# The first layer of a two-block transformer in another order: attention first, retention head by head, the convolution spread and finished last

## The chip, the cores and the metric

The kernel runs on one core of one Trainium2 chip. Its time is the device time of one execution in microseconds (us). The core's engines run their own instruction queues in program order and meet through semaphores: PE (TensorE, matmuls), DVE (VectorE), ACT (ScalarE), POOL (GpSimd) and SP (SyncE, which issues most DMAs).

## The reference

256 tokens of width 1024 in float32 go through two layers of a first block, and then two layers of a second block with product-key experts. The change touches the first block alone. One of its layers, cut:

```python
def hybrid_layer(x, ...):
    h = rms_norm(x, norm_g)
    z = h @ w_in                       # 1024 x 14848
    (c_glu, c_gate, r_q, r_k, r_v, r_gate, a_q, a_k, a_v, a_gate, g_logit) = jnp.split(z, offsets, axis=-1)
    y_conv = conv_module(c_glu, c_gate, ...) @ w_conv_out
    y_ret = retention_branch(r_q, r_k, r_v, r_gate, ...) @ w_ret_out      # 4 heads, 2048 x 1024
    y_attn = window_attention_branch(a_q, a_k, a_v, a_gate, ...) @ w_attn_out   # 16 heads
    g = jax.nn.sigmoid(g_logit + b_gate).reshape(B, S, N_BRANCH, D)
    merged = g[:, :, 0] * y_conv + g[:, :, 1] * y_ret + g[:, :, 2] * y_attn
    return x + merged @ w_out
```

conv_module forms a * sigmoid(b) from the two halves of c_glu, convolves each of 1024 channels over the tokens with 31 taps, normalises every token over the channels, and applies two silu gates. Retention rotates q and k, multiplies q k^T by a decay (forward and backward in one 256 x 256 matrix here), applies it to v, normalises each head and gates it. Attention normalises and rotates q and k, and takes a softmax over a window of 128 tokens to either side, with a sink.

## The kernel before, in words

`first_layer` is one body that a loop runs twice. All large products are made from **units**: 78 pieces of weight of 128 x 2048 floats (1 MB), in the order that `plan_first` writes out by hand. SP loads each unit into one of two raw buffers (L343) once the unit two places earlier has been converted. ACT copies it to `w_hi` in the fp32r format (L558, `heads`), DVE subtracts to get `w_lo` (L725, `rests`), and PE makes three products, hi hi, hi lo and lo hi, into a PSUM slot. Three buffers of `w_hi` and `w_lo` let the conversion run up to two units ahead. A **wide unit** (layout B, L408) gives 256 output columns, transposed; two **half units** (layout A, L431) give 512 output columns for all tokens, in two slots. PSUM has four slots for units (`psA`) and four small banks (`psS`).

The plan is a list of steps, and every engine walks through the whole list in order. A step with units has PE's matmuls, ACT's `heads` for the units up to one behind the next step's first, DVE's `rests` for the same units, DVE's wait for `unit_done`, and DVE's read-out of the slot. Steps of kind T have small matmuls or vector work of their own:

- glu_b, glu_a, cgate: the convolution's input and its gate; aq, akv, agate: attention's query, key and value, gate; tq, tk: their transposes; rq, rk, rv, rgate: retention's; g0, g1, g2: the gates of the three branches; out0, out1, out2: the products with w_conv_out, w_ret_out, w_attn_out, each added to `merged`; final: the product with w_out.
- `taps` (L779) are 248 instructions of DVE, 31 taps for each of 8 channel tiles. A quota of them is issued at the end of each step with units between glu_b 1 and conv_mean, in proportion to the units passed. conv_mean (PE sums all channels, L463) waits for the last tap; conv_centre, conv_var and conv_scale (L893 to L908) follow, and end with `a_hi`, `a_lo`, the input of out0.
- attn_start and attn_probs issue PE's scores of a pair of heads, DVE's mask and maximum (L917, L920), ACT's exponentials (L647), PE's transposes (L490) and ACT's copies of them. attn_values has PE's product with the values (L500) and DVE's scaling (L940). attn_act transposes the result and casts it to hi and lo.
- decays and ret_scores make the decayed scores of a head (L951, L961), ret_values the product with v, then the head's normalisation (L968 to L982, with POOL's rstd), ret_out its transposes and casts. merge_act does the same for `merged`.

From unit 28 to 75 SP loads, ahead of every second unit, a tile `ada` for the second block, and DVE multiplies it by a row (L718, 24 instructions, behind a rest).

The order of steps before: glu_b and glu_a (8 units), cgate (4), aq, akv, agate (10), rq and rk of all heads (8), conv_mean, conv_centre, g0, conv_var, conv_scale, g0, attn_start, out0; then eight pairs attn_probs, two half units, attn_values, the units being out0, rv (4 chunks), g2; attn_act, out2, decays; then rgate 0 to 3 and g1 with the heads' ret_scores, ret_values and ret_out between them; out1 (8 units), merge_act, final. Retention's q, k, v and gate are kept for all four heads.

Of the kernel before, what the change touches and what calls it, by code (L numbers as in the profile page):

```python
# [19 lines left out]
ACT = mybir.ActivationFunctionType  # L20
# [34 lines left out]
def plan_first():  # L55

    pl, src = Plan(), []

    def half_units(w, c0, rows=(0,)):

        for r0 in rows:
            for h in (0, 1):
                src.append((w, r0 + h * 512, c0, "A"))

    def wide_unit(w, c0):

        src.append((w, 0, c0, "B"))

    for j in range(4):
        wide_unit("w_in", GLU_B + 256 * j)  # L70
        pl.add("glu_b", "B", j, 1, 1)
        wide_unit("w_in", GLU_A + 256 * j)
        pl.add("glu_a", "B", j, 1, 1)
    for j in range(4):
        wide_unit("w_in", CGATE + 256 * j)
        pl.add("cgate", "B", j, 1, 1)
    half_units("w_in", AQ)
    pl.add("aq", "A", 0, 2, 2)
    half_units("w_in", AQ + CH)
    pl.add("aq", "A", 1, 2, 2)  # L80
    half_units("w_in", AK)
    pl.add("akv", "A", 0, 2, 2)
    pl.add("tq", "T", 0)
    half_units("w_in", AG)
    pl.add("agate", "A", 0, 2, 2)
    pl.add("tq", "T", 1)
    half_units("w_in", AG + CH)
    pl.add("agate", "A", 1, 2, 2)
    pl.add("tk", "T", 0)
    for h in range(4):  # L90
        wide_unit("w_in", RQ + 256 * h)
        pl.add("rq", "B", h, 1, 1)
        wide_unit("w_in", RK + 256 * h)
        pl.add("rk", "B", h, 1, 1)
    pl.add("conv_mean", "T")
    pl.add("conv_centre", "T")

    half_units("w_in", GL)
    pl.add("g0", "A", 0, 2, 2)
    pl.add("conv_var", "T")  # L100
    pl.add("conv_scale", "T")
    half_units("w_in", GL + CH)
    pl.add("g0", "A", 1, 2, 2)
    pl.add("attn_start", "T")
    half_units("w_conv_out", 0)
    pl.add("out0", "A", 0, 2, 2)
    between = ([("w_conv_out", CH, "out0", 1)] + [("w_in", RV + CH * c, "rv", c) for c in range(4)] +
               [("w_in", GL + 2048 + CH * c, "g2", c) for c in range(2)])
    for pair in range(8):
        pl.add("attn_probs", "T", pair)  # L110
        if pair < len(between):
            w, c0, name, c = between[pair]
            half_units(w, c0)
            pl.add(name, "A", c, 2, 2)
        pl.add("attn_values", "T", pair, slots=1)
    pl.add("attn_act", "T")
    for c in range(2):
        half_units("w_attn_out", CH * c)
        pl.add("out2", "A", c, 2, 2)
    pl.add("decays", "T")  # L120

    def rgate(c):
        half_units("w_in", RG + CH * c)
        pl.add("rgate", "A", c, 2, 2)

    rgate(0)
    pl.add("ret_scores", "T", 0)
    rgate(1)
    pl.add("ret_values", "T", 0, slots=2)
    pl.add("ret_scores", "T", 1)  # L130
    rgate(2)
    pl.add("ret_out", "T", 0)
    pl.add("ret_values", "T", 1, slots=2)
    pl.add("ret_scores", "T", 2)
    rgate(3)
    pl.add("ret_out", "T", 1)
    pl.add("ret_values", "T", 2, slots=2)
    pl.add("ret_scores", "T", 3)
    for c in range(2):
        half_units("w_in", GL + 1024 + CH * c)  # L140
        pl.add("g1", "A", c, 2, 2)
    pl.add("ret_out", "T", 2)
    pl.add("ret_values", "T", 3, slots=2)
    pl.add("ret_out", "T", 3)
    for c in range(2):
        half_units("w_ret_out", CH * c, (0, 1024))
        pl.add("out1", "A", c, 4, 2)
    pl.add("merge_act", "T")
    for c in range(2):
        half_units("w_out", CH * c)  # L150
        pl.add("final", "A", c, 2, 2)
    assert len(src) == pl.units
    return pl, src
# [84 lines left out]
def first_layer(nc, env, l, inp):  # L238
# [18 lines left out]
    ones = pb("f_ones", [P, P], offset=pb.at[0])  # L257
# [6 lines left out]
    conv_at = pb.at[0]  # L264
# [5 lines left out]
    rv = pb("f_rv", [P, NT, 2048], offset=conv_at)  # L270
    pt = pb("f_pt", [P, 2, CH], offset=conv_at + 16384)
# [6 lines left out]
    rg = pb("f_rg", [P, NT, 2048], offset=attn_at)  # L278
    rqT = pb("f_rqT", [P, KT, T])
    rkT = pb("f_rkT", [P, KT, T])  # L280
    assert pb.at[0] <= nc.sbuf_usable_end, (pb.at[0], nc.sbuf_usable_end)

    dec = pb("f_dec", [P, 2, CH], offset=conv_at + 16384)
    rog = pb("f_rog", [P, NT, CH], offset=conv_at + 20480)
# [5 lines left out]
    qn = rqT[:, :, :].rearrange("p (t j b) n -> p t j (b n)", t=NT, j=2)  # L290
    kd = rkT[:, 0:4, :].rearrange("p (t b) n -> p t (b n)", t=NT)
# [4 lines left out]
    with ExitStack() as cx:  # L296
# [5 lines left out]
            s_ready s_masked s_negmax s_exp s_sink pt_ready pt_read o_ready m_add  # L302
# [12 lines left out]
        for name, count in (("norm", 4), ("tq0", 2), ("tq1", 2), ("tk", 2), ("conv", 2)):  # L315
            small[name] = m
            m += count
        m_attention = m
        small_after = {}
        for name, count in (("attn_act", 4), ("rs0", 1), ("rs1", 1), ("ro0", 2), ("rs2", 1), ("ro1", 2), ("rs3", 1), ("ro2", 2), ("ro3", 2),  # L320
                            ("merge_act", 4)):
            small_after[name] = m
            m += count
# [9 lines left out]
        with nc.Block() as block:  # L333

            @block.sync
            def _(sp):
# [8 lines left out]
                sp.dma_start(BG[:, :], bias_of(0)).then_inc(S["in_bg"], 16)  # L345
# [24 lines left out]
            def _(pe):  # L370
# [9 lines left out]
                def transposes(first, src, waits=None):  # L380

                    for b in range(4):
                        bank = small_bank(first + b)
                        if waits:
                            waits(b)
# [10 lines left out]
                for s in steps:  # L396
# [14 lines left out]
                    elif kind == "A":  # L411
# [4 lines left out]
                        elif name == "out1":  # L416
                            pe.wait_ge(S["small_read"], small["ro3"] + 2)
                        elif name == "final":
                            pe.wait_ge(S["small_read"], small["merge_act"] + 4)
                        own = name in ("out0", "out2", "final")  # L420
                        for v in range(s["nu"]):
# [3 lines left out]
                            xh, xl = (a_hi, a_lo) if own or (name == "out1" and v < 2) else (h_hi, h_lo)  # L425
# [31 lines left out]
                    elif name in ("conv_mean", "conv_var"):  # L457

                        i = int(name == "conv_var")
                        bank = small_bank(small["conv"] + i)  # L460
                        pe.wait_ge(S[("conv_y", "conv_sq")[i]], 1)
                        for kt in range(KT):
                            last = nc.tensor.matmul(bank[:, 0:T], ones[:, :], (cy, tmpx8)[i][:, kt, :], start=kt == 0, stop=kt == KT - 1)  # L463
# [45 lines left out]
                    elif name == "merge_act":  # L509
                        pe.wait_ge(S["m_done"], 4)  # L510
                        transposes(small["merge_act"], merged)
                    elif name == "ret_scores":
                        bank = small_bank(small[f"rs{j}"])
                        for jt in range(2):
                            for k in range(2):
                                last = nc.tensor.matmul(bank[:, jt * T:(jt + 1) * T], rkT[:, 2 * j + k, jt * P:(jt + 1) * P],
                                                        rqT[:, 2 * j + k, :], start=k == 0, stop=k == 1)
                        last.then_inc(S["small_ready"], 1)
                    elif name == "ret_values":
                        pe.wait_ge(S["acc_read"], n - 2)  # L520
                        pe.wait_ge(S["small_read"], small[f"rs{j}"] + 1)
                        for t in range(NT):
                            for jt in range(2):
                                last = nc.tensor.matmul(psA[:, (n + t) % 4, :], dec[:, j % 2, jt * T + t * P:jt * T + (t + 1) * P],
                                                        rv[:, jt, j * CH:(j + 1) * CH], start=jt == 0, stop=jt == 1)
# [22 lines left out]
            def _(act):  # L548
# [37 lines left out]
                for s in steps:  # L586
# [7 lines left out]
                    elif name in ("agate", "rgate"):  # L594
                        if name == "rgate" and j == 0:
                            act.wait_ge(S["m_add"], 4)
# [10 lines left out]
                    elif name in ("g0", "g1", "g2"):  # L607
# [4 lines left out]
                        if j == 1 and name != "g1":  # L612

                            act.dma_start(BG[:, :], bias_of(2 if name == "g0" else 1)).then_inc(S["in_bg"], 16)
# [3 lines left out]
                    elif name == "conv_scale":  # L618
# [14 lines left out]
                    elif name == "rv":  # L633
                        act.wait_ge(S["unit_done"], s["u"] + s["nu"])
                        act.wait_ge(S["act_lo"], 1)
                        for t in range(NT):

                            act.wait_ge(S["acc_read"], n + t)
                            nc.scalar.activation(rv[:, t, j * CH:(j + 1) * CH], psA[:, (n + t) % 4, :], ACT.Copy).then_inc(S["acc_read"], 1)
# [26 lines left out]
                    elif name == "merge_act":  # L666
                        cast_heads(small["merge_act"], a_hi, 4)
# [10 lines left out]
                    elif name == "ret_out":  # L678
                        cast_heads(small[f"ro{j}"], (a_hi if j < 2 else h_hi)[:, 4 * (j % 2):4 * (j % 2) + 4, :], 2)

            @block.gpsimd
            def _(pool):
# [8 lines left out]
                nc.gpsimd.memset(ones[:, :], 1.0 / D).then_inc(S["const_ready"], 1)  # L691
# [14 lines left out]
            def _(dve):  # L706
# [23 lines left out]
                casts = [1]  # L730
# [34 lines left out]
                def taps(upto):  # L765
                    for i in range(tap_next[0], min(upto, taps_total)):
# [5 lines left out]
                        if k == 0:  # L772
                            if f == 0:
                                dve.wait_ge(S["const_ready"], 3)
# [11 lines left out]
                u_tap0, u_tap1 = by[("glu_b", 1)]["u"], by[("conv_mean", 0)]["u"]  # L786
                bc8 = lambda ap: ap.rearrange("p (o n) -> p o n", o=1).to_broadcast([P, KT, T])
# [1522 lines left out]
```

## Time and profile before

| | us |
|---|---|
| median of 3 runs | 3386.2 |
| lowest and highest | 3382.99, 3386.82 |
| the profiled execution | 3387.57 |
| its span, first to last instruction | 3385.8 |
| PE busy in it | 2969.2 (88%) |
| DVE busy | 2337.0 (69%) |
| ACT busy | 1481.5 (44%) |
| POOL busy | 438.9 (13%) |

Busy shares are means over the whole span. A line of the profile is known by its engine, line and tiles (out<-in). Matmuls overlap, so the duration of one is longer than the distance from start to start. A wait is idle time of an engine, put down to what ended it.

### The profile page before, as it was taken

How to read it: one execution, taken by the hardware profiler on the slowest of the kernel's cores; microseconds unless marked ns; L12 is line 12 of the kernel's file. 1: busy time of each engine (PE TensorE's matmuls, PEld its weight loads, DVE VectorE, ACT ScalarE, POOL GpSimd, SP SyncE). 2: the span in 40 equal slices, each digit the busy share in tenths (PEclk: the TensorE clock that was granted, in tenths of full speed). 3: DMA queues.
4: the chain of work that ended last, by engine and by line, in shares of the span. 5: the costliest groups of instructions: out<-in, count | busy, mean ns of one | idle time of the engine just before them, and what ended most of it. 6: DMA issues, size and time to landing. Idle time of an engine off the chain costs nothing. (4 is left out here: it accounts for less than half of the span.)

```text
span 3385.8 us, 46486 instructions
## 1 busy us (share of the span) xinstructions
PE 2969.2 (88%) x17972; PEld 2637.9 (78%) x17972; DVE 2337.0 (69%) x4103; ACT 1481.5 (44%) x2250; POOL 438.9 (13%) x249
## 2 busy tenths in 40 slices
PE   6887999697699977599889999996779988999998
PEld 5775877586588666499879988885669978998887
DVE  4997676399866746379696666775549688556665
ACT  3333533232254323244574445443334466444554
POOL 0100000000000000089500000000038910000000
PEclk9998999799899998799999999997789999999999
DMA  5443454443345344055416767774235522555654
GB/s 192 149 154 131 187 193 156 176 165 143 112 193 191 158 169 156 27 181 187 131 44 216 235 230 241 257 244 164 75 114 180 186 64 89 187 181 192 205 191 157
DMA packets 128286, 558.91 MB, mean 165 GB/s; under 512 B 15115, under 2 KB 18988, under 8 KB 102572
## 3 DMA queue, kind: packets, MB, share of 16 engines
q1 hardware_dynamic: 127052, 551.14, 47.2%
q10 hardware_dynamic: 1008, 4.72, 0.4%
q8 instruction: 146, 2.39, 0.3%
q14 instruction: 80, 0.66, 0.1%
HBM read 547.37 MB, written 9.49 MB: 164 GB/s over the span
## 5 line engine op out<-in xcount | busy, mean ns | idle before, releaser
L1837 PE MATMUL e_ps<-k_hhi,e_hi 128*128 128x256 f32 x2304 | 651.6, 283 | 29.1 <-POOL e_lo L1822 29.1
L1837 PE MATMUL e_ps<-k_hlo,e_hi 128*128 128x256 f32 x2304 | 647.5, 281 | 0.0
L1837 PE MATMUL e_ps<-k_hhi,e_lo 128*128 128x256 f32 x2304 | 647.1, 281 | 0.0
L2095 DVE TENSOR_TENSOR e_lo<-e_raw,e_hi 128x1024 fp32r<-128x1024 f32 x394 | 483.2, 1226 | 182.9 <-ACT e_hi L1919 179.3
L1919 ACT ACTIVATE e_hi<-e_raw 128x1024 fp32r<-128x1024 f32 x544 | 571.3, 1050 | 27.6 <-DMA e_raw<-down 25.8
L725 DVE TENSOR_TENSOR f_wlo<-f_raw,f_whi 128x2048 fp32r<-128x2048 f32 x156 | 356.0, 2286 | 186.7 <-ACT f_whi L558 186.7
L1837 PEld LDWEIGHTS e_ps<-k_hhi,e_hi 128*128 128x128 f32 x2304 | 436.6, 189 | 29.9 <-POOL e_lo L1822 29.7
L558 ACT ACTIVATE f_whi<-f_raw 128x2048 fp32r<-128x2048 f32 x156 | 296.3, 1911 | 369.0 <-DMA f_raw<-ws 271.1
L1837 PEld LDWEIGHTS e_ps<-k_hlo,e_hi 128*128 128x128 f32 x2304 | 437.0, 190 | 0.0
L1837 PEld LDWEIGHTS e_ps<-k_hhi,e_lo 128*128 128x128 f32 x2304 | 435.3, 189 | 0.0
L1822 POOL TENSOR_TENSOR e_lo<-e_raw,e_hi 128x1024 fp32r<-128x1024 f32 x150 | 384.1, 2577 | 90.1 <-ACT e_hi L1919 89.5
L1871 PE MATMUL e_ps<-e_hi,e_ghi 128*128 128x512 f32 x1024 | 317.2, 391 | 2.3 <-DVE e_glo L2114 2.3
L1871 PE MATMUL e_ps<-e_lo,e_ghi 128*128 128x512 f32 x1024 | 318.3, 392 | 0.0
L1871 PE MATMUL e_ps<-e_hi,e_glo 128*128 128x512 f32 x1024 | 317.8, 392 | 0.0
L431 PE MATMUL f_psA<-f_whi,k_hhi 128*128 128x512 f32 x672 | 271.5, 404 | 36.3 <-DVE f_wlo L725 33.0
L431 PE MATMUL f_psA<-f_wlo,k_hhi 128*128 128x512 f32 x672 | 266.7, 397 | 0.0
L431 PE MATMUL f_psA<-f_whi,k_hlo 128*128 128x512 f32 x672 | 265.5, 395 | 0.0
L1971 ACT ACTIVATE e_ghi<-e_a 128x256 fp32r<-128x256 f32 x256 | 106.9, 417 | 350.7 <-PE e_ps L1871 350.7
L1871 PEld LDWEIGHTS e_ps<-e_hi,e_ghi 128*128 128x128 f32 x1024 | 192.1, 188 | 45.0 <-issue 3.0
L1871 PEld LDWEIGHTS e_ps<-e_hi,e_glo 128*128 128x128 f32 x1024 | 192.3, 188 | 42.8
L1871 PEld LDWEIGHTS e_ps<-e_lo,e_ghi 128*128 128x128 f32 x1024 | 192.4, 188 | 41.1
L408 PE MATMUL f_psA<-k_hhi,f_whi 128*128 128x256 f32 x640 | 182.0, 284 | 34.5 <-DVE f_wlo L725 21.5
(334 smaller groups left out, 5069.3 us busy)
## 6 DMA issues: line engine op xcount, KB each, us to landing
f_raw<-ws SPq DMA_DIRECT2D x156, 1024.0 KB, 5.6
e_raw<-down SPq DMA_DIRECT2D x288, 512.0 KB, 3.6
e_raw<-up SPq DMA_DIRECT2D x256, 512.0 KB, 3.7
f_x<-ada SPq DMA_DIRECT2D x48, 512.0 KB, 3.7
s_raw<-ws SPq DMA_DIRECT2D x24, 1024.0 KB, 4.9
e_ada<-ada SPq DMA_DIRECT2D x48, 512.0 KB, 4.6
f_x<-out SPq DMA_DIRECT2D x4, 1024.0 KB, 6.0
f_const<-consts SPq DMA_DIRECT2D x2, 1104.0 KB, 7.2
```

The lines of the kernel that those rows point to most:

```text
L408: last = nc.tensor.matmul(psA[:, n % 4, f * T:(f + 1) * T], w[:, c:c + P], x[:, kt, :], start=kt == 0 and i == 0, stop=kt == KT - 1 and i ...
L431: last = nc.tensor.matmul(psA[:, (n + t) % 4, :], x[:, kt, ts_], w[:, k * CH:(k + 1) * CH], start=v == 0 and k == 0 and i == 0, stop=v == ...
L558: nc.scalar.activation(w_hi[:, u % NW, :], raw[:, u % NRAW, :], ACT.Copy).then_inc(S["hi_ready"], 1)
L725: V.tensor_tensor(w_lo[:, u % NW, :], raw[:, u % NRAW, :], w_hi[:, u % NW, :].bitcast(F32), ALU.subtract).then_inc(S["lo_ready"], 1)
L1822: nc.gpsimd.tensor_tensor(lo[:, i % RING, :], raw[:, i % RING, :], hi[:, i % RING, :].bitcast(F32), ALU.subtract).then_inc(S["lo_pool"], 1)
L1837: last = nc.tensor.matmul(psD(n), w, h, start=kt == 0 and i == 0, stop=kt == KT - 1 and i == 2)
L1871: last = nc.tensor.matmul(psY(t, c), g[:, b, tok], w[:, r, c * CH:(c + 1) * CH], start=x == 0 and i == 0, stop=x == NE - 1 and i == 2)
L1919: nc.scalar.activation(hi[:, i % RING, :], raw[:, i % RING, :], ACT.Copy).then_inc(S["hi_ready"], 1)
L1971: nc.scalar.activation(g_hi[:, x % 2, :], A[:, x, :], ACT.Copy).then_inc(S["g_hi_ready"], 1)
L2095: V.tensor_tensor(lo[:, i % RING, :], raw[:, i % RING, :], hi[:, i % RING, :].bitcast(F32), ALU.subtract).then_inc(S["lo_dve"], 1)
```

## The change

The plan has the same 78 units in another order. Attention's inputs come right behind glu, and attn_start is followed at once by attn_probs 0. The units between attn_probs and attn_values are now g2 (two half units, pairs 0 and 3), rq and rk of heads 0 and 1 (one wide unit each, pairs 1, 2, 4, 5) and rv of heads 0 and 1 (pairs 6 and 7). Retention follows with q, k, v and gate in two buffers, so heads 2 and 3 make theirs after heads 0 and 1 are through; w_ret_out is split in its two halves of rows, out1a (heads 0 and 1) and out1b (heads 2 and 3). cgate stands beside the last head, conv_mean behind the third cgate, and the rest of the convolution between out1b, g0 and out0 at the end. The taps are spread over the units from glu_b 1 to conv_mean, with a share of 0.4 in the attention pairs. The gate product of the convolution and its casts become steps of their own (conv_gate, conv_cast). The rotary's second product is written back to its PSUM slot. The ones that conv_mean multiplies with are written over the mask after the last mask was read.

The diff, cut:

```diff
     for j in range(4):
-        wide_unit("w_in", GLU_B + 256 * j)
-        pl.add("glu_b", "B", j, 1, 1)
...
+        wide("glu_b", GLU_B, j)
+        wide("glu_a", GLU_A, j)
+    half("aq", "w_in", AQ, 0)
+    half("aq", "w_in", AQ, 1)
+    half("akv", "w_in", AK, 0)
     pl.add("tq", "T", 0)
+    half("agate", "w_in", AG, 0)
     pl.add("tq", "T", 1)
+    half("agate", "w_in", AG, 1)
     pl.add("tk", "T", 0)
+    pl.add("attn_start", "T")
+    for pair in range(8):
+        pl.add("attn_probs", "T", pair)
+        if pair in (0, 3):
+            half("g2", "w_in", GL + 2048, pair // 3)
+        elif pair in (1, 4):
+            wide("rq", RQ, pair // 3)
+        elif pair in (2, 5):
+            wide("rk", RK, pair // 3)
+        else:
+            half("rv", "w_in", RV, pair - 6)
+        pl.add("attn_values", "T", pair, slots=1)
+    pl.add("attn_act", "T")
+    pl.add("decays", "T")
+    half("rgate", "w_in", RG, 0)
+    half("out2", "w_attn_out", 0, 0)
+    pl.add("ret_scores", "T", 0)
+    half("out2", "w_attn_out", 0, 1)
+    pl.add("ret_scores", "T", 1)
+    half("rgate", "w_in", RG, 1)
+    pl.add("ret_values", "T", 0, slots=2)
+    half("g1", "w_in", GL + 1024, 0)
+    pl.add("ret_out", "T", 0)
+    pl.add("ret_values", "T", 1, slots=2)
+    half("g1", "w_in", GL + 1024, 1)
+    pl.add("ret_out", "T", 1)
+    wide("rq", RQ, 2)
+    wide("rk", RK, 2)
+    half("rv", "w_in", RV, 2)
+    half("out1a", "w_ret_out", 0, 0)
+    pl.add("ret_scores", "T", 2)
+    half("rgate", "w_in", RG, 2)
+    pl.add("ret_values", "T", 2, slots=2)
+    half("out1a", "w_ret_out", 0, 1)
+    pl.add("ret_out", "T", 2)
+    wide("rq", RQ, 3)
+    wide("rk", RK, 3)
+    half("rv", "w_in", RV, 3)
+    pl.add("ret_scores", "T", 3)
+    half("rgate", "w_in", RG, 3)
+    pl.add("ret_values", "T", 3, slots=2)
+    wide("cgate", CGATE, 0)
+    wide("cgate", CGATE, 1)
+    pl.add("ret_out", "T", 3)
+    wide("cgate", CGATE, 2)
     pl.add("conv_mean", "T")
+    wide("cgate", CGATE, 3)
     pl.add("conv_centre", "T")
+    half("out1b", "w_ret_out", 0, 0, (1024,))
     pl.add("conv_var", "T")
     pl.add("conv_scale", "T")
+    half("out1b", "w_ret_out", 0, 1, (1024,))
+    pl.add("conv_gate", "T")
+    half("g0", "w_in", GL, 0)
+    pl.add("conv_cast", "T")
+    half("g0", "w_in", GL, 1)
+    half("out0", "w_conv_out", 0, 0)
+    half("out0", "w_conv_out", 0, 1)
+    pl.add("merge_act", "T", 0)
+    pl.add("merge_act", "T", 1)
+    half("final", "w_out", 0, 0)
+    half("final", "w_out", 0, 1)
...
-    ones = pb("f_ones", [P, P], offset=pb.at[0])
+    ones = con["mask"][:, 0:P]
...
-    rv = pb("f_rv", [P, NT, 2048], offset=conv_at)
...
+    rg = pb("f_rg", [P, 2, NT, CH], offset=attn_at)
...
+    rqT = pb("f_rqT", [P, 4, T])
+    rkT = pb("f_rkT", [P, 4, T])
+    rv = pb("f_rv", [P, 2, NT, CH])
...
+                    elif name == "conv_gate":
                         act.wait_ge(S["conv_p"], 1)
+                        act.wait_ge(S["unit_done"], done("out1b", 1))
                         nc.scalar.activation(a_hi[:, :, :], cy[:, :, :], ACT.Copy, scale=0.25).then_inc(S["act_hi"], 1)
...
+                pool.wait_ge(S["s_masked"], 8)
+                nc.gpsimd.memset(ones, 1.0 / D).then_inc(S["ones_ready"], 1)
...
+                u_attn0, u_attn1 = by[("attn_start", 0)]["u"], by[("attn_act", 0)]["u"]
+                tap_share = [0.4 if u_attn0 <= u < u_attn1 else 1.0 for u in range(u_tap0, u_tap1)]
...
+                slot_by_act = {s["n"] + s["ns"] for s in steps if s["name"] == "rv"}
...
+                    if s["ns"] and n in slot_by_act and name != "attn_values":
+                        dve.wait_ge(S["acc_read"], n)
...
-                        own.step(V.tensor_tensor(m1, x, cos, ALU.mult))
-                        V.tensor_tensor(m2, x, sin, ALU.mult).then_inc(S["acc_read"], 1)
-                        dve.wait_ge(S["acc_read"], n + 1)
...
+                        own.step(V.tensor_tensor(dst, x, cos, ALU.mult))
+                        own.link(V.tensor_tensor(x, x, sin, ALU.mult))
+                        own.step(V.tensor_tensor(dst[:, 0, :], dst[:, 0, :], x[:, 1, :], ALU.subtract))
+                        V.tensor_tensor(dst[:, 1, :], dst[:, 1, :], x[:, 0, :], ALU.add).then_inc(S["acc_read"], 1)
...
-                        taps(min(known, taps_total * (s["u"] + s["nu"] - u_tap0) // (u_tap1 - u_tap0)))
+                        taps(min(known, int(taps_total * sum(tap_share[:s["u"] + s["nu"] - u_tap0]) / sum(tap_share))))
```

## Rows read from the trace of the kernel before

**Rows 1.** Window of one pass: length, busy us of each engine, clock, DMA.

```profile
26.00:644.00 618.00, 524.34 (x2808) 445.25 (x2808) 452.01 (x673) 229.28 (x265) 16.03 (x26) 0.94 0.44 164
```

**Rows 2.** Timeline: PE's first matmul of a pass, DVE behind the last.

```profile
46.66 0.58 PE L408 MATMUL f_psA<-k_hhi,f_whi 128*128 128x256 f32 x1 [6.53 <-DVE k_hlo L756]
...
637.50 1.29 DVE L991 TENSOR_TENSOR f_x<-f_psA,f_x 128x512 f32<-128x512 f32 x2 [9.59 <-PE f_psA L431]
```

**Rows 3.** PE's waits, 46 to 638 us: us in total, times, longest.

```profile
PE f_psA L431 <- DVE f_wlo L725: 25.3, 6, 9.0
PE f_psS L463 <- DVE f_cy L779: 16.5, 1, 16.5
PE f_psA L408 <- DVE f_wlo L725: 10.5, 7, 2.1
```

**Rows 4.** Windows of that pass, columns as in Rows 1.

```profile
62.00:269.00 207.00, 163.65 (x1110) 149.55 (x1109) 200.13 (x372) 63.79 (x50) 9.75 (x12) 0.93 0.43 156
310.00:605.00 295.00, 282.16 (x1320) 228.53 (x1320) 197.87 (x245) 126.85 (x178) 4.86 (x8) 0.97 0.48 183
```

**Rows 5.** Timeline of DVE, an aq step: start, us, line, shape.

```profile
129.29 1.27 DVE L830 TENSOR_REDUCE f_stat<-f_tg 128x8 f32<-128x512 f32 x2
...
136.52 7.20 DVE L779 SCALAR_TENSOR_TENSOR f_cy<-f_vpad,f_par,f_cy 128x256 f32<-128x256 f32 x18
```

**Rows 6.** Timeline of DVE: a rotary unit, and the taps after it.

```profile
246.29 0.68 DVE L860 TENSOR_TENSOR f_tg<-f_psA,f_const 128x512 f32<-128x512 f32 x1
...
248.28 3.65 DVE L779 SCALAR_TENSOR_TENSOR f_cy<-f_vpad,f_par,f_cy 128x256 f32<-128x256 f32 x9
```

**Rows 7.** Timeline of DVE over one attention pair, mask to mask.

```profile
399.80 1.23 DVE L917 TENSOR_TENSOR f_tmp<-f_psS,f_const 128x1024 f32<-128x1024 f32 x1 [0.17 <-PE f_psS L473]
...
406.80 2.29 DVE L725 TENSOR_TENSOR f_wlo<-f_raw,f_whi 128x2048 fp32r<-128x2048 f32 x1 [4.32 <-ACT f_whi L558]
409.01 1.22 DVE L718 SCALAR_TENSOR_TENSOR f_x<-f_x 128x1024 f32<-128x1024 f32 x1
410.15 0.08 DVE L718 DVE_READ_ACCUMULATOR f_x<-f_x 128x1 f32 x1
...
413.55 0.15 DVE L932 TENSOR_TENSOR f_stat<-f_stat 128x4 f32<-128x4 f32 x1
...
414.73 1.21 DVE L917 TENSOR_TENSOR f_tmp<-f_psS,f_const 128x1024 f32<-128x1024 f32 x1
```

**Rows 8.** Timeline of DVE: ret_values of a head, to the scores after it.

```profile
487.59 1.29 DVE L968 BATCH_NORM_STATS2 f_stat<-f_psA 128x6 f32<-128x512 f32 x2 [0.75 <-PE f_psA L524]
...
493.69 0.68 DVE L961 SCALAR_TENSOR_TENSOR f_dec<-f_psS,f_dec 128x512 f32<-128x512 f32 x1
```

**Rows 9.** Timeline of ACT: the tanh behind units 6 and 8.

```profile
87.00 0.60 ACT L566 ACTIVATE f_tmp<-f_psA 128x512 f32<-128x512 f32 x1 [2.84 <-PE f_psA L408]
...
97.88 0.60 ACT L566 ACTIVATE f_tmp<-f_psA 128x512 f32<-128x512 f32 x1 [1.58 <-PE f_psA L408]
```

**Rows 10.** Timeline of PE: a pair's first matmul, values, next pair's first.

```profile
400.52 0.48 PE L431 MATMUL f_psA<-f_whi,k_hhi 128*128 128x512 f32 x1
...
411.60 1.89 PE L500 MATMUL f_psA<-f_av,f_pt 128*128 128x64 f32 x16
...
415.34 0.48 PE L431 MATMUL f_psA<-f_whi,k_hhi 128*128 128x512 f32 x1
```

**Rows 11.** Timeline of DVE: the last addition of out1.

```profile
607.74 0.69 DVE L885 TENSOR_TENSOR f_merged<-f_merged,f_tmp 128x512 f32<-128x512 f32 x1
```

**Rows 12.** Timeline of PE: the matmuls of conv_mean and of conv_var.

```profile
268.73 5.65 PE L463 MATMUL f_psS<-f_cy,f_ones 128*128 128x256 f32 x16 [16.52 <-DVE f_cy L779]
...
285.22 3.62 PE L463 MATMUL f_psS<-f_tmp,f_ones 128*128 128x256 f32 x16
```

**Rows 13.** Timeline of DVE and ACT: the chain behind conv_var, its ends.

```profile
288.88 0.42 DVE L896 TENSOR_SCALAR f_rt<-f_psS 128x256 f32<-128x256 f32 x1 [1.44 <-PE f_psS L463]
...
296.68 1.92 ACT L622 ACTIVATE f_tmp<-f_cy 128x2048 f32<-128x2048 f32 x1 [5.55 <-DVE f_cy L901]
```

More of the change, by code:

```diff
@@ L67, in wide_unit, with wide @@
         src.append((w, 0, c0, "B"))
-    for j in range(4):
-        wide_unit("w_in", GLU_B + 256 * j)
-        pl.add("glu_b", "B", j, 1, 1)
[L72 to L82, printed above, removed]
+    def wide(name, c0, j):
+        wide_unit("w_in", c0 + 256 * j)
+        pl.add(name, "B", j, 1, 1)
@@ L109, in plan_first @@
[L109 to L151, printed above, removed]
+    half("out1b", "w_ret_out", 0, 1, (1024,))
[4 more added lines that the diff above has]
+    half("out0", "w_conv_out", 0, 0)
@@ L378, in small_bank, with transposes @@
                     return psS[:, i % 4, :]
-                def transposes(first, src, waits=None):
-                    for b in range(4):
+                def transposes(first, src, banks=range(4)):
+                    for b in banks:
                         bank = small_bank(first + b)
-                        if waits:
-                            waits(b)
                         for kk in range(2):
@@ L415, in _ @@
                             pe.wait_ge(S["small_read"], small["attn_act"] + 4)
-                        elif name == "out1":
+                        elif name == "out1a":
+                            pe.wait_ge(S["small_read"], small["ro1"] + 2)
+                        elif name == "out1b":
                             pe.wait_ge(S["small_read"], small["ro3"] + 2)
                         elif name == "final":
-                            pe.wait_ge(S["small_read"], small["merge_act"] + 4)
-                        own = name in ("out0", "out2", "final")
+                            pe.wait_ge(S["small_read"], small["merge_act1"] + 2)
+                        own = name in ("out0", "out1a", "out1b", "out2", "final")
                         for v in range(s["nu"]):
@@ L424, in _ @@
                             wh, wl = w_hi[:, u % NW, :], w_lo[:, u % NW, :]
-                            xh, xl = (a_hi, a_lo) if own or (name == "out1" and v < 2) else (h_hi, h_lo)
+                            xh, xl = (a_hi, a_lo) if own else (h_hi, h_lo)
                             for t in range(NT):
@@ L462, in _ @@
                         for kt in range(KT):
-                            last = nc.tensor.matmul(bank[:, 0:T], ones[:, :], (cy, tmpx8)[i][:, kt, :], start=kt == 0, stop=kt == KT - 1)
+                            last = nc.tensor.matmul(bank[:, 0:T], ones, (cy, tmpx8)[i][:, kt, :], start=kt == 0, stop=kt == KT - 1)
                         last.then_inc(S["small_ready"], 1)
@@ L873, in _ @@
                             V.tensor_tensor(tg[:, t, j * CH:(j + 1) * CH], A[t], BG[:, j * CH:(j + 1) * CH], ALU.add).then_inc(S["acc_read"], 1)
-                    elif name in ("out0", "out1", "out2"):
+                    elif name in ("out0", "out1a", "out1b", "out2"):
                         for t in range(NT):
```

113 lines of the change are left out of this document (47 added, 66 removed).

## Prediction

> **What bounds the kernel now.** I read the windows first. The first layer runs twice; one pass takes 618 us [rows 1] and the second is alike, so 1236 of 3386 us, and the change touches nothing else. PE's first and last matmul of a pass lie 590.8 us apart (46.66 to 637.5) [rows 2]. Next, PE's waits in this stretch: 52.3 us are for DVE in three lines, 35.8 for f_wlo (the rest, or low half, of a weight unit, L725) and 16.5 for f_cy (the convolution's last tap) [rows 3]; the other seven lines are small. The windows say where: from 62 to 269 us DVE is busy 200 of 207 us and PE 164; from 310 to 605 PE is busy 282 of 295 and DVE 198 [rows 4]. So the first third of the layer is bound by DVE's queue and the rest by PE. All 248 taps lie in the first third.
>
> To cost this I add up DVE's queue. Its prices, from start to start: a rest 2.20 us [rows 7], a tap 0.396 (18 of them in 7.20, less the tail) and the query rows of an aq step 7.2, the wait for POOL's rstd in them [rows 5]; a rotary unit 2.0 [rows 6]; a modulation 1.15, a two-chunk read-out 1.2, an attention read-out 1.2, a mask with its maximum 2.6 [rows 7]; one head's ret_values 6.1 [rows 8]. With these, units 3 to 29 of the kernel before need 27 rests 59.4, taps 98, glu and cgate 5, aq, akv and agate 23, rotary 16: some 202 us, in a stretch in which DVE was busy 200 of 207. So the sum is a ruler for this queue.
>
> **The change, part by part.** PE's work stays: 78 units and the same small steps. A wide unit takes 5.44 us (two in 10.88) [rows 9], a pair of half units 11.1 [rows 10]. Times below count from the layer's first matmul.
>
> (a) Units 0 to 7 (glu). The tap quota falls from 8.9 to 4.8 a unit (248 over 47 whole units and 12 at 0.4). DVE then needs 2.2 + 1.9 + 0.35 = 4.5 us a unit against PE's 5.44. PE binds; unit 6 ended 40.3 us after the first matmul [rows 2, 9], and unit 7 ends at 45.7.
>
> (b) aq, aq, akv, agate, agate. aq's units end at 56.6; DVE starts on them at 57.4 and binds from there: 7.2 + 3.8 of taps, then 4.4 + 7.2 + 3.8, 4.4 + 5.9 + 3.8, and twice 4.4 + 1.2 + 3.8. That is 59.3 us, to 116.7. PE waits some 8 us in it; of the 25.3 us of L431 all but the longest, 9.0, lay here [rows 3].
>
> (c) A new hole. attn_start and attn_probs 0 now stand next to each other, where out0's two units stood between. So PE has nothing while DVE masks pair 0 (2.6), ACT exponentiates (4.32 from mask to rest less a head of 1.9 and the sink terms: 2.0 [rows 7]) and PE transposes (1): the first matmul of g2 comes at 122.5, 7 us of them idle.
>
> (d) The attention pairs. DVE and ACT form a closed loop, each in program order: mask, exponentials, heads of the next units, rests, read-out, values, next mask. A pair of two units turns in 14.93 us (mask to mask), PE's own turn is 14.82 [rows 7, 10]. Pairs of one unit (rq, rk) cut PE's to 9.2, but the loop only to 4.32 + 2.2 + 2.1 + 0.8 + 1.2 + 2.6 = 13.2. Four of these are 52.8; g2's two 15.2 and 18.1 (the first one's second head waits for a PE that has just gone slow); rv's two 12.6 and 11.4 (masks end). The loop starts at 124, so values 7 ends at 234. PE's work in these 110 us is 96.
>
> (e) Units 30 to 60, retention. DVE binds again: 31 rests 68.2; 16 modulations 18.4; 148 taps 58.8; rgate, out2, g1 and ret_out 14.4; scores 2.4; ret_values 24.4; rotary 8.2; out1a 5.5 (a fused product and an addition of 0.69 for each of four chunks [rows 11]); cgate 1.8; casts, decays and the first head behind the decays 10. Together 212.1. I add 7 us for rests whose head comes late, and the last tap falls at 453. PE gets to conv_mean some 10 us earlier: that hole was 16.5. The wait for ret_values' rstd goes, since units lie behind each.
>
> (f) conv_mean to the end. conv_mean 5.3 (5.65 after a wait, 3.62 without one [rows 12]), cgate 5.5, out1b 11.1, conv_var 3.3, out1b 11.1: 489.5. Behind conv_var runs the chain to the end of the tanh, 9.7 us [rows 13], then head 66 1.9 and its rest 2.2, and a read-out of out1b before it: unit 66 starts 4 us late (9.0 before, when the gate products stood there as well). Then conv_gate: from rest 66, rest 67 with a modulation 3.4, read-out 2.7, two products 4.6, cast 1.9, head 68 1.9, rest 2.2 are 16.7 us against 12.6 of g0's first half: 4 us more. g0's second half starts at 510, out0 ends at 545, its read-out, the second half of merge_act and the casts at 553.5, final 22.2 later; with 1.5 us of lower clock after each of three waits, 577.5.
>
> So a layer's matmuls span 577.5 us for 590.8: 13.3 less, both layers 26.6. The cover that is spent: in (c) out0 no longer hides the first mask, and in (d) single units don't hide the loop. Together these take back 21 us of what the taps release.
>
> At nothing: the memset of the ones moves behind the eighth mask on POOL, ahead of retention's rstd, long before conv_mean. ACT's wait for out1b ahead of the cast comes behind conv_p, which is later; heads 68 and 69 are queued behind it, and are in the 16.7. DVE's new wait for ACT's copies of rv comes when DVE is late anyway; uncovered, it would cost 1.2 us twice. The bias loads on ACT's queue and SP's order of ada tiles (from unit 28) stay as they were; 33 of the taps' units now run beside ada tiles.
>
> Not shown by the trace: the rotary's second product goes back into PSUM, and both halves read it there. Nearest rows: PSUM to SBUF 0.68 us for 512 columns, SBUF to SBUF 0.69 [rows 6, 11]. I take no difference; 0.1 us either way for 32 instructions is 3 us a layer. The Trainium skill (Perfetto Trace Analysis, Optimizing Scalar/DVE Operations) gives DVE about 125 ns of access overhead per instruction on PSUM and 60 on SBUF; by that, 24 instructions that newly touch PSUM would cost 1.6 us a layer, an estimate, and the sum would be 3363. The two rows show no such step. The lower clock after a wait costs between 0 and 2.0 us a time [rows 12]; 1.5 leans to the dearer row, as the waits are over 3 us. The 7 us in (e) have the ends 0 and a whole head (1.9) for each of 15 steps, 29; I stay low because a unit has a step of 14 us to land in.
>
> **The rivals.** *Spread taps leave DVE always ahead.* Then the 52.3 us go and (c) comes, 7.5: 45 a layer less, 3387.6 - 90 = 3298. For it: DVE is busy 452 of 618 us [rows 1]. Against: DVE stands idle for 4.32 us in a pair in which it is late [rows 7]; order binds there, not load. The Trainium skill (Perfetto Trace Analysis, Optimization Strategy) says that interleaving regimes with different busiest engines may help; the loop's rows speak against the full gain of it here. Half way (the loop turns at PE's pace, 13 us a layer) is 3335.
>
> *DVE's queue comes to conv_mean still later: slower than before.* conv_mean now stands behind nearly all DVE work, and each wait inside that queue ends up there. In retention ACT's order (tanh, casts, decay, then heads) decides when a rest may start. If each of 15 two-unit steps waits half of the pair's 4.32 us, 32 us take the place of my 7, and a layer is 12 us longer than before: 3387.6 + 24 = 3412. It decides from 1.4 us a step (13.3 + 7 over 15). For it: the pair's row, the same two queues in turn [rows 7]. Against: in retention DVE has taps and read-outs to do while a head is made.
>
> *No change.* (c) to (e) cost 13 us more than summed, for instance by loops of 14.9 in all pairs and a dearer start of (e): within 7 us of 3386.
>
> **How the numbers follow.** The profiled execution took 3387.6 us (span 3385.8); less 26.6 it is 3361.0. The median of the runs lies 1.4 lower, so 3360. Chances: this sum (3330 to 3379) 0.66; the faster rivals 0.10; no change 0.12; slower 0.12. A difference under 0.2% (6.8 us) is hardly told from none. So faster 0.76, same 0.12, slower 0.12. The range is 3330 to 3386: down by the open costs (7 in (e), 3 for PSUM, 4.5 for the clock, twice), up into the unchanged case, with less than 2 in 10 outside.
>
> **What would show it.** PE without waits in the glu units; a hole of 7 to 10 us between tk and the first g2 matmul, ended by ACT's exponentials; single pairs some 13 us apart; a wait of 5 to 15 us at conv_mean for f_cy; two waits of 4 us for f_wlo behind conv_scale and conv_gate; no wait for f_rog. It is wrong if PE waits over 20 us a layer for f_wlo in retention (the slower rival), or if single pairs turn at 9.2 (the faster one).

## The result, and the profile after

The changed kernel took 3369.5 us (median; 3364.4 to 3373.3), the kernel before 3385.5 beside it: ratio 0.995 (95% interval 0.9931 to 0.9968), 16 us or 0.5% faster. The forecast was 3360. The profiled execution after took 3370.0 us (span 3368.3), 17.5 less than the one before.

The two passes of the first layer, as windows (length, busy us of PE, PEld, DVE, ACT, POOL with their instructions, granted clock, DMA share, GB/s), are the lines that answer to [rows 1]:

```profile
26.00:632.00 606.00, 523.99 (x2808) 444.31 (x2808) 457.08 (x681) 228.26 (x265) 16.30 (x29) 0.95 0.45 167
632.00:1246.00 614.00, 526.81 (x2808) 446.41 (x2808) 456.98 (x681) 228.26 (x265) 15.88 (x25) 0.93 0.44 165
```

The work is the same to a few instructions; only the waits differ. PE's waits in the first pass, against [rows 3] (us in total, times, longest):

```profile
PE f_psA L429 <- DVE f_wlo L726: 20.8, 11, 4.3
PE f_psS L462 <- DVE f_cy L780: 9.4, 1, 9.4
...
PE f_psS L472 <- DVE f_tmp L924: 5.6, 2, 4.5
PE f_psS L385 <- DVE f_merged L887: 5.3, 1, 5.3
PE f_psS L385 <- issue: 5.0, 1, 5.0
PE f_psS L489 <- ACT f_tmp L647: 4.7, 4, 2.4
PE f_psA L404 <- DVE f_wlo L726: 3.0, 2, 1.8
```

In the three lines of [rows 3] 52.3 us have become 33.2. But 10 us of new waits stand in L472 (scores) and L489 (transposes of the exponentials), and 5 at attn_act (L385, its releaser not shown; it falls right behind DVE's read-out of the eighth pair). These are the hole at attn_start and the late loop of the attention pairs. PE's wait for f_rog (5.7 us before) is gone. The hole in PE's timeline (start, us, instruction, wait in brackets):

```profile
159.87 1.14 PE L472 MATMUL f_psS<-f_kT,f_qT 64*128 64x256 f32 x8 [1.42 <-ACT f_kT L633]
165.48 2.09 PE L472 MATMUL f_psS<-f_kT,f_qT 64*128 64x256 f32 x8 [4.47 <-DVE f_tmp L924]
169.04 1.97 PE L489 MATMUL f_psS<-f_const,f_tmp 128*128 128x128 f32 x8 [1.47 <-ACT f_tmp L647]
```

It is 7.4 us, ended by ACT's copy of kT, DVE's mask and ACT's exponentials. And a pair of one unit on DVE, mask to mask, against [rows 7]:

```profile
228.31 1.22 DVE L924 TENSOR_TENSOR f_tmp<-f_psS,f_const 128x1024 f32<-128x1024 f32 x1
...
235.29 2.29 DVE L726 TENSOR_TENSOR f_wlo<-f_raw,f_whi 128x2048 fp32r<-128x2048 f32 x1 [4.32 <-ACT f_whi L559]
237.50 0.68 DVE L865 TENSOR_TENSOR f_rqT<-f_psA,f_const 128x512 f32<-128x512 f32 x1
238.10 0.69 DVE L866 TENSOR_TENSOR f_psA<-f_psA,f_const 128x512 f32<-128x512 f32 x1
...
239.49 0.87 DVE L780 SCALAR_TENSOR_TENSOR f_cy<-f_vpad,f_par,f_cy 128x256 f32<-128x256 f32 x2
...
241.46 1.22 DVE L924 TENSOR_TENSOR f_tmp<-f_psS,f_const 128x1024 f32<-128x1024 f32 x1
```

One turn takes 13.15 us with the same idle 4.32 as before. PE's own turn for one unit is 9.5 (below), so here the loop sets the pace, where a pair of two units hid it. PE's first conv_mean matmul, against [rows 12], waits 9.42 for 16.52:

```profile
499.72 2.90 PE L462 MATMUL f_psS<-f_cy,f_const 128*128 128x256 f32 x6 [9.42 <-DVE f_cy L780]
```

### The profile page after: what moved, and what is told of

Same layout as the page of the kernel before. It is cut to its first block and busy times, and to the rows that moved or that the text cites. A ratio compares the mean times of both kernels' runs of the same rounds, so it can differ in the third digit from the quotient of the medians.

```text
span 3368.3 us, 46522 instructions
## 1 busy us (share of the span) xinstructions
PE 2971.8 (88%) x17972; PEld 2635.4 (78%) x17972; DVE 2346.4 (70%) x4119; ACT 1478.5 (44%) x2250; POOL 440.4 (13%) x249
## 5 line engine op out<-in xcount | busy, mean ns | idle before, releaser
L429 PE MATMUL f_psA<-f_whi,k_hhi 128*128 128x512 f32 x608 | 249.6, 411 | 42.8 <-DVE f_wlo L726 42.8
L429 PE MATMUL f_psA<-f_whi,k_hlo 128*128 128x512 f32 x608 | 244.3, 402 | 0.0
L429 PE MATMUL f_psA<-f_wlo,k_hhi 128*128 128x512 f32 x608 | 243.9, 401 | 0.0
L2120 DVE TENSOR_TENSOR e_glo<-e_a,e_ghi 128x256 fp32r<-128x256 f32 x256 | 108.7, 425 | 132.9 <-ACT e_ghi L1977 132.9
```

The lines of the kernel that those rows point to most:

```text
L429: last = nc.tensor.matmul(psA[:, (n + t) % 4, :], x[:, kt, ts_], w[:, k * CH:(k + 1) * CH], start=v == 0 and k == 0 and i == 0, stop=v == ...
L2120: V.tensor_tensor(g_lo[:, x % 2, :], A[:, x, :], g_hi[:, x % 2, :].bitcast(F32), ALU.subtract).then_inc(S["g_lo_ready"], 1)
```

## Experiments

**Where the order costs: the hole and the pairs' loop.** e1 fills the hole, e2 takes ACT's exponentials out of the loop.

```diff
 # e1: plan
-    half("agate", "w_in", AG, 1)
     pl.add("tk", "T", 0)
     pl.add("attn_start", "T")
+    half("agate", "w_in", AG, 1)
 # e2: ACT, attn_probs, ahead of "if j < 7: exps(j + 1)"
+    nxt = steps[steps.index(s) + 1]
+    if nxt["nu"]:
+        heads(nxt["u"] + nxt["nu"] + 1)
```

> The kernel after, with the second agate pair of half units moved behind attn_start (tk and the first scores come before it), so that PE has 11 us of work while pair 0 is masked and exponentiated. The hole in the kernel after is 7.4 us a layer in three waits (1.42, 4.47, 1.47). My theory: DVE is the late engine there, so the mask's 2.6 us now stand in its queue ahead of the unit's rests, and only some 4 us a layer come back: 3369.5 - 8 = 3362. Rival, PE's hole is a plain loss: 15 less, 3355. Rival, DVE's queue sets the time alone: the 7 us turn up as waits for f_wlo at the next units, 3369.

> The kernel after, with one change of ACT's program order: in each attention pair the heads of the next units come before the exponentials of the next pair. My theory (the closed loop mask, exponentials, heads, rests): the exponentials' 2.0 us leave the loop, pairs of one unit turn in 11.2 instead of 13.2 to 13.7 us, and PE's waits inside the pairs (7 to 9 us a layer) fall to 2 to 4: about 5 us a layer, 3360. Rival, DVE's own load (taps and rests) sets the turn: no change, 3369. Rival, the exponentials now come too late for the transposes: slower, 3375 or more.

e1 took 3365.0 us (ratio to before 0.9942, 0.9928 to 0.9955): 4.5 less than the kernel after, between the theory (3362) and the rival in which the waits turn up later (3369), and within what the intervals leave open (they overlap). Its trace says where the rest went: the first g2 matmul comes 6.6 us earlier (164.0 for 170.7), the end of the last values only 2.3 (274.3 for 276.6). PE's waits inside the pairs grow from 7.2 us to 11.1; the second g2 pair, which waited 0.2 us in the kernel after, reads in e1:

```profile
198.39 1.14 PE L472 MATMUL f_psS<-f_kT,f_qT 64*128 64x256 f32 x8 [1.11 <-DVE f_tmp L924]
...
201.94 1.97 PE L489 MATMUL f_psS<-f_const,f_tmp 128*128 128x128 f32 x8 [2.42 <-ACT f_tmp L647]
```

e2 took 3334.9 us (0.9852, 0.9835 to 0.9868): 34.6 less, where I expected 10. The mechanism was right, its size far off. On DVE the same single pair reads:

```profile
221.14 1.22 DVE L927 TENSOR_TENSOR f_tmp<-f_psS,f_const 128x1024 f32<-128x1024 f32 x1
...
223.91 2.29 DVE L729 TENSOR_TENSOR f_wlo<-f_raw,f_whi 128x2048 fp32r<-128x2048 f32 x1
...
230.62 1.22 DVE L927 TENSOR_TENSOR f_tmp<-f_psS,f_const 128x1024 f32<-128x1024 f32 x1
```

The head is there when the mask is done; a turn is 9.48 us, PE's own. The whole of attention, in the kernel after and in e2:

```profile
169.00:277.00 108.00, 100.39 (x624) 88.46 (x624) 69.79 (x117) 52.14 (x108) 0.20 (x1) 0.95 0.32 117
169.00:266.00 97.00, 96.64 (x624) 85.86 (x624) 74.02 (x122) 52.94 (x110) 0.20 (x1) 0.98 0.41 151
```

From the first g2 matmul to the end of the last values that is 10.7 us a pass (105.9 to 95.3), and attn_act's wait falls from 4.95 to 1.26: 14.4 of the 15.6 us by which the first pass is shorter. I had counted only PE's direct waits inside the pairs and taken less than all of them; the wait behind the last pair belongs to the same loop, and so does the time in which PE is busy at less than the full clock after waits (100.4 us busy at a mean clock of 0.95, 96.6 at 0.98, for the same 624 matmuls).

**The same edits where the theory says they do nothing, and together.** e5 is e2's edit in the kernel before; e6 is e1 and e2.

> The kernel before, with ACT's heads of the next units ahead of the next pair's exponentials, the edit that took the kernel after from 3369.5 to 3334.9. My theory: the closed loop of DVE and ACT costs only where a pair has one unit; all pairs of the kernel before but the last have two, and turned in 14.93 us against PE's own 14.82, so nothing is to be had: 3380 to 3386. Rival: the new order of ACT is worth as much in any order of units, some 17 us a layer: 3351.

> Heads first, and the second agate pair behind attn_start. Alone the second edit brought the first g2 matmul 6.6 us earlier and the end of attention only 2.3, as the pairs' loop took the rest. My theory: with the loop no longer late the 6.6 us a layer stay to the end: 3334.9 - 13 = 3322. Rival: DVE's queue eats them at the next place where it is late (retention, conv_mean): 3330 or more.

e5: 3385.2 us, ratio 0.9998 (0.9986 to 1.0011). The edit that is worth 34.6 us in the new order is worth nothing in the old one, whose pairs, all but the last, have two units. e6: 3325.1 us (0.9823, 0.9808 to 0.9838), 9.8 below e2. The hole's filling, 4.5 us alone, gives 9.8 when the loop no longer eats it, though the intervals do not tell the two apart; the 13 expected are not reached. In the trace the last values end 8.1 us earlier than in e2 in the first pass and 7.3 in the second. At conv_mean 4.7 and 6.1 us of this are left, at the pass's last matmul 2.7 and 6.3. So the rival has a part in it: in the first pass the queues behind attention take most of the gain. Together the two costs of the new order were 44.4 us, 22.2 a layer.

**Load against order: the taps left out, and the taps as dense as before.**

```diff
 # e3 (kernel after), e4 (kernel before): in taps()
+    if 0 < k < TAPS - 1:
+        tap_done[i] = tap_done[i - 2]
+        continue
 # and in masked()
+    if p == 0:
+        dve.wait_ge(S["acc_read"], by[("agate", 1)]["n"] + 2)
 # e12: kernel after
-    u_tap0, u_tap1 = by[("glu_b", 1)]["u"], by[("conv_mean", 0)]["u"]
+    u_tap0, u_tap1 = by[("glu_b", 1)]["u"], by[("attn_act", 0)]["u"]
     # and the share in attention 1.0 for 0.4
```

> The kernel after with only the first and the last tap of each of the eight channel tiles (16 of 248 taps; the other 232 are left out): 92 us of DVE's work a layer are gone, the order is the same. My theory, order binds in attention: the waits of the aq stage (7.0), of retention (7.0) and at conv_mean (9.4) go, the hole, most of the pairs' loop, attn_act and the tail stay: 3369.5 - 2 x 23.4 = 3323, with up to 4 us a layer from shorter loops 3315. Rival, load binds everywhere: the pairs' waits and attn_act's go too, 3299 or less.

> The kernel before with the same 232 taps left out. Its waits for f_wlo in the first third (16.3 and 10.5 us a layer) and for the last tap (16.5) go, the 9.0 us behind conv_scale stay: 3385.5 - 2 x 43.3 = 3299. My theory says that without the taps the old order is the better one by 10 us a layer, because it has neither the hole at attn_start nor pairs of one unit: about 19 us below the other kernel without taps. Rival, the order costs nothing: both give the same time within 7 us.

> The kernel after in its new order, but with the taps at the density of the kernel before: all 248 over the 28 units up to attn_act, 8.9 a unit, in attention too. By my prices: glu and the aq stage 17 us a layer later (4.1 taps more a unit, less PE's slack in glu), attention 33 us longer (7 taps more in each of 12 units, 2.8 us each, inside the closed loop), retention without taps 17 to 20 shorter (its waits 7.0 and conv_mean's 9.4 go): 30 a layer more, 3430. So the spreading is what makes the new order pay. Rival: DVE has room in attention (idle 36 us of 106) and early taps cost nothing there: 3369 or less, since conv_mean no longer waits.

e3 took 3307.1 us (0.9762, 0.9742 to 0.9782), e4 3286.5 (0.9714, 0.9694 to 0.9734). Both came 8 to 16 us below their sums, but the difference is the theory's: without the taps the old order is the faster one by 20.6 us (the wait added ahead of the first mask ends no idle time in e3; PE's scores do). e12 took 3410.6 us (1.0069, 1.0048 to 1.0090), 24.5 above the kernel before and 41 above the kernel after, less than the 60 expected. So two comparisons, one without the taps and one with the old density, put the price of the new order at 20 to 25 us, and the spreading within the new order gives 41; the change's 16 is what is left of it. The second comparison is not the order alone: at that density e12 has taps in attention's loop, where the kernel before has none. And the price is net: against the 44.4 us of the hole and the loop stands what the order gives back elsewhere, as PE's wait for f_rog.

In e12 the waits stand where they were expected, from the aq stage to attn_act (9.8 us there), and PE is granted a mean clock of 0.86 in the stretch:

```profile
160.00:300.00 140.00, 108.60 (x631) 94.06 (x629) 104.99 (x201) 51.05 (x113) 0.20 (x1) 0.86 0.28 102
```

**Where taps may stand: share 1.0 in attention (e8), and with heads first (e7).**

```diff
-    tap_share = [0.4 if u_attn0 <= u < u_attn1 else 1.0 for u in range(u_tap0, u_tap1)]
+    tap_share = [1.0 if u_attn0 <= u < u_attn1 else 1.0 for u in range(u_tap0, u_tap1)]
```

> The kernel after with share 1.0 in attention, ACT's order unchanged. My theory: there each tap lies inside the closed loop, so 27 more taps lengthen attention by 9 to 11 us a layer and take 8.5 from the aq stage, retention and conv_mean: 3371. Rival: DVE is idle 36 us of the 106 of attention and takes the taps there for nothing: 3369.5 - 17 = 3353.

> Heads first, and the taps' share in attention 1.0 instead of 0.4: 27 more taps (10.7 us) there, fewer in the aq stage and in retention. With heads first DVE is busy 74 of 97 us in attention and PE has no wait. My theory: there the taps are now hidden, and the last tap falls 8 us a layer earlier, so the wait of 9.7 us at conv_mean shrinks to 2: 3334.9 - 16 = 3319. Rival: pairs of one unit (DVE idle 0.7 of 9.5 us) are too full for 2.4 more taps each, and attention grows by what retention loses: 3333.

e8: 3380.3 us (0.9983, 0.9969 to 0.9996), 11 above the kernel after, where 2 were expected (the two intervals just miss each other); the rival's 3353 is out. In its trace attention, from the first g2 matmul to the end of the last values, takes 114.8 us for 105.9, so 8.9 of the 10.7 us of taps come on top, and a single pair on DVE turns in 13.95 us for 13.15:

```profile
232.46 1.22 DVE L924 TENSOR_TENSOR f_tmp<-f_psS,f_const 128x1024 f32<-128x1024 f32 x1
...
246.41 1.21 DVE L924 TENSOR_TENSOR f_tmp<-f_psS,f_const 128x1024 f32<-128x1024 f32 x1
```

DVE's 36 idle us in attention take hardly a tap, because they lie in a loop. The 8.5 us that were to come back elsewhere did not: conv_mean waits 10.0 us. e7: 3333.1 us (0.9844, 0.9827 to 0.9861), no better than e2, and this refuted me. Attention took the taps for nothing, as I said (its last values end at 266.2, as in e2), but the wait at conv_mean stayed:

```profile
PE f_psS L462 <- DVE f_cy L783: 9.6, 1, 9.6
```

From the last values to conv_mean, e2 and then e7:

```profile
266.00:484.00 218.00, 199.43 (x1027) 164.33 (x1025) 202.86 (x318) 79.95 (x67) 4.86 (x8) 0.98 0.49 188
266.00:484.00 218.00, 200.25 (x1026) 165.37 (x1025) 198.24 (x305) 80.25 (x67) 4.86 (x8) 0.98 0.49 189
```

DVE has 4.6 us less to do and is idle 19.8 us instead of 15.1. Of the 4.7 us more, 2.1 are waits for heads (11.2 for 9.1) and 2.0 are waits for ACT's tanh ahead of f_rg (2.4 for 0.4). A head waits for the transfer of its unit into f_raw, as here in e7 (DVE, SP's queue, ACT, DVE):

```profile
442.01 0.08 DVE L722 DVE_READ_ACCUMULATOR f_x<-f_x 128x1 f32 x1
442.27 0.33 SPq L355 DMA_DIRECT2D f_x<-ada  x1
442.79 2.01 SPq L341 DMA_DIRECT2D f_raw<-ws  x2
448.44 1.91 ACT L559 ACTIVATE f_whi<-f_raw 128x2048 fp32r<-128x2048 f32 x1 [5.60 <-DMA f_raw<-ws]
450.39 2.29 DVE L729 TENSOR_TENSOR f_wlo<-f_raw,f_whi 128x2048 fp32r<-128x2048 f32 x1 [2.32 <-ACT f_whi L559]
```

A transfer needs a raw buffer that an earlier rest has freed. But ahead of every second unit SP also loads a tile `ada` (L355), and waits there until DVE has done its modulation of the tile before (L722); the units' loads (L341) stand behind that in SP's order. SP's waits in the same stretch of e7:

```profile
SPq L355 <- DVE f_x L722: 166.9, 16, 17.8
SPq L341 <- DVE f_wlo L729: 26.0, 15, 4.8
```

So rest, modulation, load and head form a closed loop again, and SP's wait in it is mostly for the `ada` tile and not for a raw buffer. How much of the idle time this loop holds is not shown: no run gave `ada` a second tile or changed the number of raw buffers.

**What sets conv_mean (e9).**

```diff
-    u_tap0, u_tap1 = by[("glu_b", 1)]["u"], by[("conv_mean", 0)]["u"]
+    u_tap0, u_tap1 = by[("glu_b", 1)]["u"], by[("cgate", 0)]["u"]
```

> Heads first, and the taps spread so that the last one falls with the unit before cgate 0: the last three cgate units have none (13 taps, 5.2 us), each other unit 0.3 taps more. In the run with share 1.0 the wait at conv_mean stayed at 9.6 us though 14 taps fewer stood in retention, so the total of DVE's work there does not set it. My theory now: only the queue of the last four steps does (ret_values 3, its products, three rests with two modulations, cgate's products and the taps, 23 us for 17 of PE), so without taps behind it conv_mean no longer waits: 9.7 us a layer less, less 2 for the denser taps, 3334.9 - 16 = 3319. Rival, all of DVE's work between attention and conv_mean counts: the same time, 3333 to 3336.

3318.9 us (0.9798, 0.9777 to 0.9819), 16 below e2, as expected. conv_mean follows the unit before it without a wait and at full pace (compare 5.65 and 3.62 in [rows 12]):

```profile
478.10 3.61 PE L462 MATMUL f_psS<-f_cy,f_const 128*128 128x256 f32 x16
```

The taps spread evenly up to conv_mean put the last of them behind three rests and ret_values 3. In all seven kernels with their 248 taps spread so (the kernel after, e1, e2, e6, e7, e8, e10) conv_mean waits 9.4 to 10.0 us in the first pass, whatever came before: the wait is made in these last steps.

**The tail, and all together (e10, e11).**

```diff
 # e10: ACT, conv_scale, behind the square root
+    nxt = by[("out1b", 1)]
+    heads(nxt["u"] + nxt["nu"] + 1)
     act.wait_ge(S["conv_u"], 1)
 # ACT, conv_gate
+    nxt = by[("g0", 0)]
+    heads(nxt["u"] + nxt["nu"] + 1)
     act.wait_ge(S["conv_p"], 1)
 # e11, DVE, besides e9's edit with share 0.8
-    rests(s["u"] + s["nu"] + 1)
+    rests(s["u"] + s["nu"] + ((name, j) != ("out0", 1)))
```

> The kernel with heads first and the agate pair in the hole (3325), with the same edit at two more places: at conv_scale ACT makes the two heads of the next units between the square root and the tanh, at conv_gate ahead of the cast. PE waits there 4.3 and 3.1 us for f_wlo. My theory: the heads wait in ACT's order only; DVE then makes the rests right after its last scale operation, and PE saves 4 at the first place and 2 at the second: 3325 - 12 = 3313. Rival, DVE's own chain (scale, read-outs, gate products) sets these units: 3325.

> All together: heads first in attention and in the tail, the agate pair in the hole, no taps in the last three cgate units (share 0.8 in attention), and one rest fewer ahead of out0 1's read-out, for which PE waits 5.7 us ahead of merge_act's second half. If the terms add up, 3325 - 12 for the tail, - 16 for conv_mean, - 4 for merge_act: 3293. Rival, what one gives the next queue takes (as the hole's gain was taken by the pairs in the kernel after): 3310.

e10: 3309.5 us (0.9772, 0.9752 to 0.9791), 15.6 below e6. DVE's rest of unit 66 behind the last scale operation, in e6 and in e10:

```profile
518.94 2.29 DVE L729 TENSOR_TENSOR f_wlo<-f_raw,f_whi 128x2048 fp32r<-128x2048 f32 x1 [3.78 <-ACT f_whi L559]
```

```profile
514.08 2.28 DVE L733 TENSOR_TENSOR f_wlo<-f_raw,f_whi 128x2048 fp32r<-128x2048 f32 x1
```

PE's first wait is gone, the second falls from 3.1 to 1.5. e11: 3280.8 us (0.9694, 0.9675 to 0.9713), 3.1% below the kernel before: no gain was taken by the next queue. It is 12 us below the sum that was expected; by the gains of e9 and e10 as measured, and 4 for merge_act, it would be 3289.5, and no run says what the further 8.7 us are (the share of 0.8 is new in it too). With all its taps it is below the new order without them (3307) and level with the old order without them (3286, whose interval overlaps).

## Why the prediction was right, and where its sizes were off

In times from the pass's first matmul (46.40), first pass:

| step | predicted | measured |
|---|---|---|
| first g2 matmul, hole before it (c) | 122.5, 7 | 124.3, 7.4 |
| single pairs turn at (d) | 13.2 | 13.2 on DVE, mask to mask; on PE, first matmul to first matmul, 9.5, 9.8, 11.6, 13.2 |
| end of values 7 (d) | 234 | 235.1 on DVE (its read-out), 230.2 on PE |
| last tap, wait at conv_mean (e) | 453, 10 | 453.3, 9.4 |
| waits for unit 66 and 68 (f) | 4 and 4 | 4.3 and 3.8 |
| last matmul ends | 577.5 | 578.8 |

- **(a), (b)**: no wait in the glu units; 3.4, 1.5 and 2.1 us in the aq stage, 7 for the 8 of the sum.
- **(c) and (d)**: the text gave them 21 us a layer; e6 against the kernel after gives 22.2. The rival "half way (the loop turns at PE's pace)" was priced at 3335, and e2, which does just that, took 3334.9. That the two figures meet is luck: the price was 26 us from a sum of 3361, the gain 34.6 from 3369.5. The loop that (d) adds up is DVE's, and there it came out to 1 us (235.1 for 234). PE was done 5 us before that: its first singles run at its own pace, as DVE starts attention with a lead that they use up first.
- **(e)** came out to 1 us too, and so 453 is no luck. From DVE's last read-out of attention to the end of the last tap I had 219 us (212 of work and waits in it, and 7 of late heads); it took 218.1:

```profile
280.61 0.86 DVE L947 SCALAR_TENSOR_TENSOR f_ag<-f_psA,f_stat,f_ag 128x64 f32<-128x64 f32 x4
...
497.50 2.07 DVE L780 SCALAR_TENSOR_TENSOR f_cy<-f_vpad,f_par,f_cy 128x256 f32<-128x256 f32 x5
```

  DVE is idle 16 us from 277 to 500, mainly here:

```profile
DVE f_wlo L726 <- ACT f_whi L559: 8.8, 7, 2.5
DVE f_rog L985 <- POOL f_stat L688: 3.4, 4, 1.1
DVE f_alo L738 <- ACT f_ahi L573: 2.2, 3, 1.9
```

  The longest wait for a head, 2.5, is the one behind the decays, which the sum has among its 10 with the casts (f_alo); the wait for rstd (f_rog) is in the price of ret_values [rows 8]. So the late heads that the 7 stand for took 6.3. How late conv_mean is against PE does not hang on the total, as e7 and e9 show, but on the queue of the last four steps.
- **(f)** came as forecast, 125.5 us from the last tap for 124.5. Its marks do not add up as written: 553.5 and 22.2 are 575.7, so only 1.8 of the 4.5 us of lower clock stand behind them, and the rest must be in the marks before. Of its two waits the first is ACT's order again, the second about half (e10: 4.3 to 0.4, 3.1 to 1.5).
- **"The second is alike"** is the step that carried the miss of 9 us. The first pass gained 12.0 us between first and last matmul (590.8 to 578.8; 13.3 forecast), the second 4.1 (587.6 to 583.5). Of the 9.1 us between the 26.6 forecast and the 17.5 of the profile, 3.2 lie in the second pass of before, which was already shorter than the first (unread by me), 6.0 in the second pass of after, 1.3 in the first; 1.4 came back elsewhere. About 2 of the 6.0 are the glu units, in which PE binds and had a slower pace in that pass (last section), and PE's waits for f_wlo in half units are 2.2 us longer in it (23.0 for 20.8). Why is open, and these are single executions, while the runs of one kernel lie 9 us apart and more: over the fourteen kernels profiled the second pass runs from 3.9 us shorter to 4.6 longer than the first, and a sum for one pass is no more exact than that.
- **The rotary unit in PSUM**: taken at no difference, measured 1.99 us from its first product to the next tap (237.50 to 239.49), as in [rows 6] (246.29 to 248.28). By the figures of the Trainium skill (Perfetto Trace Analysis, Optimizing Scalar/DVE Operations) an instruction that newly touches PSUM would take some 65 ns longer, an estimate. The trace does not agree: by their medians the second products take 691 ns for 678, the halves 422 for 425 and 414 for 418.
- **The slower rival** (each of 15 steps waits, the time piles up at conv_mean) had its mechanism in the trace, late heads, at 0.4 us a step (6.3 over 15; my 7 are 0.5), far short of the 1.4 from which it decides.

## What to carry to other kernels

Where two engines hand work to each other in program order, add up that loop without the engine you want to keep busy, and compare it with that engine's turn for the smallest portion: below it, idle time of the other engines is no room for more work (e8), and an order that puts what is wanted next ahead of what is wanted later (here heads ahead of exponentials) can be worth more than the whole new order (34.6 us for 16). A cost hidden in one order is bare in another, so try the same edit in both (e5), and leave out the suspected work in both (e3, e4). Work spread evenly up to its deadline lands its last piece behind whatever else is queued there: end it some steps earlier.

## What I had not expected of the hardware

The 128x256 matmuls of the glu units have two paces. In the kernel after (L404, first and second pass: duration in ns least, median and most, first and last start):

```profile
L404 PE MATMUL f_psA<-k_hhi,f_whi x128: 276/276/579, 46.4 to 91.1; 128*128 128x256 f32 x128
```

```profile
L404 PE MATMUL f_psA<-k_hhi,f_whi x128: 281/281/583, 656.1 to 703.0; 128*128 128x256 f32 x128
```

Eight units take 45.2 us at the one and 47.4 at the other, with no wait in either. It is not the granted clock: inside both stretches (50 to 90 and 660 to 700 us) it is 1.00. Of the 28 passes profiled, seven show the slower pace in these units, first and second passes, all of them in kernels with the new order. What chooses the pace stays open.
